# Prompt attention: the products of the first key block are issued after the third block's transposes, with three buffers for the turned exponentials

## The edit

`PT` gets three slots instead of two, and a block's slot is its running number modulo three. TensorE's order in a pair becomes, with T a block's turns, S the second head's scores and P a block's products:

- three blocks: before T0 T1 P0 S T2 P1 P2; after T0 T1 S T2 P0 P1 P2
- four blocks: before T0 T1 P0 S T2 P1 T3 P2 P3; after T0 T1 S T2 P0 P1 T3 P2 P3
- one or two blocks: the order stays as it is

```diff
+    SLOTS = 3
...
-        PT = sb(f"{tag}_PT", [P, 2, 2, 512])
+        PT = sb(f"{tag}_PT", [P, SLOTS, 2, 512])
...
-                n = z.turned(j, b) % 2
+                n = z.turned(j, b) % SLOTS
...
                 for b in range(z.ng):
                     transposes(z, j, b, 0)
                     transposes(z, j, b, 1)
-                    if b:
-                        products(z, j, b - 1)
                     if b == z.mid and nz:
                         scores(nz, 2 * nj + 1)
-                products(z, j, z.ng - 1)
+                    if b == 2 and z.ng == 4:
+                        products(z, j, 0)
+                        products(z, j, 1)
+                for b in range(2 if z.ng == 4 else 0, z.ng):
+                    products(z, j, b)
...
-                act.copy(PT[:, z.turned(j, b) % 2, 0, 0:w], tps[0][:, 0:w]).then_inc(pt_a, 1)
+                act.copy(PT[:, z.turned(j, b) % SLOTS, 0, 0:w], tps[0][:, 0:w]).then_inc(pt_a, 1)
...
-                dve.tensor_copy(PT[:, z.turned(j, b) % 2, 1, 0:w], tps[1][:, 0:w]).then_inc(pt_b, 1)
+                dve.tensor_copy(PT[:, z.turned(j, b) % SLOTS, 1, 0:w], tps[1][:, 0:w]).then_inc(pt_b, 1)
```

## The program it belongs to

```python
def block(args):
    qb, pb = args
    s = jnp.einsum('bqhd,bkhd->bhqk', qb, k, preferred_element_type=F32) * scale
    mask = k_chunk[None, :] <= (pb // CHUNK)[:, None]
    p = jax.nn.softmax(jnp.where(mask[None, None], s, -jnp.inf), axis=-1)
    return jnp.einsum('bhqk,bkhd->bqhd', p.astype(v.dtype), v)
```

## Where the time went without the edit

| | us |
|---|---|
| time, median of 3 runs | 4023.81 (4022.28 to 4023.94) |
| the profiled execution: its own time / its span | 4028.49 / 4026.7 |
| TensorE busy, whole span | 3808.2 (95%) |
| VectorE / ScalarE busy, whole span | 1751.9 / 1326.8 |
| TensorE busy in 1880 to 1960 (mostly tiles of three blocks) | 77.88 of 80 |
| TensorE busy in 2100 to 2160 (tiles of four blocks) | 59.28 of 60 |
| transposes of the exponentials (L1487), busy | 156.5 |
| products with V (L1500), busy | 151.6 |
| waits of products for VectorE's copy in 1790 to 1995 | 1.3, 5 times |

### One profiled run, no edit

How to read it: one execution, slowest core, us unless ns; L and a number is a source line. 1 busy time by engine, 2 the same in 40 slices (tenths; PEclk the granted TensorE clock), 3 DMA queues, 4 the chain that set the end, 5 groups by cost and what they waited for, 6 DMA issues and landing times. The chain is left out here.

```text
span 4026.7 us, 58820 instructions
## 1 busy us (share of the span) xinstructions
PE 3808.2 (95%) x22764; PEld 2747.6 (68%) x22764; DVE 1751.9 (44%) x4467; ACT 1326.8 (33%) x3423; POOL 165.3 (4%) x191
## 2 busy tenths in 40 slices
PE   4999999979999888999999898999999999899999
PEld 3777777759999654666666443776777667577775
DVE  1443344345555224655555223212211222399996
ACT  1111111135555223665555100212221211255553
POOL 0000000010100000000000000000000000000000
PEclk8999999989999898999999999999999999899999
DMA  7111111232210111100000554211111111333433
GB/s 280 45 52 58 44 44 52 39 103 79 65 54 22 33 31 33 36 21 16 16 11 35 189 205 157 93 68 68 63 57 68 70 66 58 157 136 125 167 125 113
DMA packets 114801, 317.24 MB, mean 79 GB/s; under 512 B 30041, under 2 KB 48393, under 8 KB 109385
## 3 DMA queue, kind: packets, MB, share of 16 engines
q1 hardware_dynamic: 111864, 288.48, 19.7%
q0 software_dynamic: 2768, 26.47, 2.2%
HBM read 205.16 MB, written 109.74 MB: 78 GB/s over the span
## 5 line engine op out<-in xcount | busy, mean ns | idle before, releaser
L2294 PE MATMUL e_p<-e_hT,w_ahead 128*128 128x128 f32 x3264 | 410.3, 276 | 3.5 <-DMA shared<-w_in_o 3.5
L2294 PEld LDWEIGHTS e_p<-e_hT,w_ahead 128*128 128x128 f32 x3264 | 388.8, 192 | 11.5 <-issue 11.5
L515 PE MATMUL a_p<-w_even,a_hT 128*128 128x512 f32 (+2 forms) x1088 | 391.9, 521 | 0.0
L499 PEld LDWEIGHTS a_p<-a_hT,w_even 128*128 128x128 f32 x3264 | 369.7, 193 | 20.6 <-issue 20.6
L499 PE MATMUL a_p<-a_hT,w_even 128*128 128x128 f32 x3264 | 369.9, 276 | 12.5 <-DVE a_hT L313 12.5
L515 PEld LDWEIGHTS a_p<-w_even,a_hT 128*128 128x128 f32 x1088 | 205.3, 190 | 174.1 <-issue 122.2
L1630 DVE TENSOR_REDUCE q_mx<-q_sps 128x1 f32<-128x512 f32 (+4 forms) x320 | 181.4, 583 | 216.8 <-PE q_sps L1471 215.8
L2148 PE MATMUL c_b<-shared,c_oc 128*128 128x512 f32 x544 | 239.6, 599 | 19.7 <-DMA c_xt<-x_prompt 19.7
L2665 PE MATMUL h_b<-h_w,h_oT 128*128 128x512 f32 x544 | 250.4, 595 | 0.0
L2252 ACT ACTIVATE e_r<-e_p 128x512 f32<-128x512 f32 x68 | 40.6, 597 | 522.5 <-PE e_p L2300 303.6
L2148 PEld LDWEIGHTS c_b<-shared,c_oc 128*128 128x128 f32 x544 | 103.1, 192 | 154.8 <-issue 147.1
(11 more groups left out here) (438 smaller groups left out, 6256.2 us busy)
## 6 DMA issues: line engine op xcount, KB each, us to landing
scr_qkg<-e_r SPq DMA_DIRECT2D x68, 512.0 KB, 2.6
h_rq<-scr_qkg SPq DMA_DIRECT2D x17, 2048.0 KB, 10.5
scr_iz<-e_r SPq DMA_DIRECT2D x34, 512.0 KB, 2.6
scr_qkv<-a_cv SPq DMA_DIRECT2D x17, 768.0 KB, 3.2
d_sc<-scr_qkv SPq DMA_DIRECT2D x17, 768.0 KB, 4.3
wa<-w_ada SPq DMA_DIRECT2D x8, 1536.0 KB, 15.0
w_ahead<-w_ada POOLq DMA_DIRECT2D x8, 1536.0 KB, 7.6
w_ahead<-w_in_o POOLq DMA_DIRECT2D x6, 2048.0 KB, 9.3
```

Source lines behind the costliest of these rows:

```text
L499: mm = pe.matmul(bank[g][:, (c % 4) * P:(c % 4 + 1) * P], w[:, k, c * P:(c + 1) * P], hT[:, p, k, :], start=k == 0, stop=k == KD - 1)
L515: mm = pe.matmul(dst[:, 0:b - a], hT[:, p, k, :], w[:, k, a:b], start=k == 0, stop=k == KD - 1)
L2294: mm = pe.matmul(bank[n % 4][:, c * P:(c + 1) * P], w[k][:, a:a + P], hT[:, p, k, :], start=k == 0, stop=k == KD - 1)
```

## On the chip

New time over old: 0.9963, so close to no change.

The changed kernel takes 4008.01 us, the median of 7 runs (4004.1 to 4011.68), against 4023.81 us (4019.93 to 4026.39, 7 runs) before: a ratio of 0.9963, 95% interval 0.9951 to 0.9975. That is 15.8 us or 0.37% less, about four times the gain that was forecast and outside the range given.

What follows compares the result with a forecast made beforehand. The prediction took TensorE to bound the kernel where the change acts. Its terms, 1.8 + 0.4 + 1.6 = 3.8 us less of 4023.8, gave 4020 us, 8 in 10 between 4015 and 4024.5.

Steps and rivals of the forecast that it cites:

- TensorE bounds the stretch: Where the change acts, TensorE is busy 59.28 of 60 us among long tiles, 77.88 of 80 among three-block tiles.
- its instructions stay the same: The diff removes no TensorE instruction, so it can win only idle time and what joining two runs of products saves.
- The wait of the last products for VectorE's copy of the turned exponentials: It vanishes: about 0.45 us in each of four nine-piece pairs, 1.8 us, plus 0.4 us in wider tiles.
- One change between kinds of work less: In all 32 pairs of three and four blocks, joining products saves an estimated 0.05 us each, 1.6 us.
- That the early scores would find their banks free: Four blocks: fourth bank wanted near 2167.2, its exponentials read out by 2166.66, so no new wait appears.
- the danger that the prediction named: Early scores reach a bank ScalarE has not finished; 0.5 us in 32 pairs, 4036 us; slower by over 0.2%: 0.03.
- The wait of 0.24 us ahead of the second turn: In four-block tiles, the 0.24 us wait ahead of the second turn stays.
- The sum: Over the kernel, 1.8 + 0.4 + 1.6 = 3.8 us less of 4023.8, some 0.1%.

## Looking back

### Why the prediction was wrong

**What set the measured outcome.** For each pair of heads TensorE turns (transposes) the exponentials, multiplies them with V (the products) and makes scores of the next pair. The new order takes one run of products out of the middle of each pair of three or four blocks, and TensorE, the bounding engine, pays for every visit to products, which use two 64-column halves of its array between work on the whole array. In a pair of fourteen pieces of 128 keys that visit cost 0.34 us (10.70 us before, 10.36 after), with no wait saved. One run of products put back between the halves of the third turn cost 0.30 us a pair and brought the kernel from 4008.0 to 4016.8 us; with the products widened to the whole array the same extra run cost 0.00 us a pair, and so did half a turn put between two banks of scores. That makes 10.9 of the 15.6 us that the pairs lost; the rest, 4.7 us net, is waits, nearly all in the tiles of three blocks.

**That TensorE bounds the stretch, and that its instructions stay the same: right.** It was busy 97 to 99% of the time there, and the 15.6 us that the pairs lost match the 15.8 us between the kernel's medians.

**The wait of the last products for VectorE's copy of the turned exponentials, 1.8 us in the nine-piece tile and 0.4 us in the wider ones: right in kind, too small in size.** Measured from start to start, the last runs of products were longer before the change than runs of as many products without a wait by 2.1 us in the nine-piece tile, near the forecast, but also by 1.4 at ten pieces, 1.1 at eleven and 1.1 at twelve, 5.6 us in all. After the change nothing of it was left. The prediction took the profile's list of waits for complete. Over the attention it shows, before and after (engine, line waited for: us, times, longest),

```profile
PE q_o L1500 <- DVE q_PT L1640: 2.6, 10, 0.3
```

```profile
PE q_o L1501 <- DVE q_PT L1643: 1.3, 5, 0.3
```

so the list gave up 1.3 us of the 5.6. The trace models a matmul's end, and a wait in the middle of a run stretches the run's length instead of showing as idle. The busy time of equal runs tells it: before the change, this row of a ten-piece pair

```profile
1845.62 1.89 PE L1500 MATMUL q_o<-q_PT,V 128*64 128x128 f32 x24
```

has 24 products printed with 1.89 us, where a fourteen-piece pair has 24 in 1.53. Nearly all of the missing 0.36 us was that wait, and it stood in the trace of before: with the scores moved early and as many runs of products as before, the same run took 1.53 us.

**One change between kinds of work less, 0.05 us a pair and 1.6 us in all: this is the step that failed.** It measured 0.34 to 0.35 us a pair. The estimate set the printed length of one run, 1.09 us for sixteen products, against a pitch of 0.06 us in a longer run; these two figures give 0.13 us, and nothing in the prediction leads from them to 0.05. From start to start two runs of sixteen took 1.03 + 1.02 us and thirty-two in one run 1.90, which already makes 0.15. The other 0.19 us did not stand in the products' rows at all but in their neighbours': turns took 0.09 us more ahead of products than ahead of scores, scores 0.10 us more behind products than behind turns. Over 31 pairs (the very last pair of the attention has no scores to move, and took 8.80 us instead of 8.52) 0.35 us makes 10.9 us.

The Trainium skill, "TensorEngine Tiling (Array Packing)", section "Tiling Modes", key properties, states that changing the tiling mode, and not just the tile, drains TensorE. The times of the runs fit it: 0.30 us for a visit to 64-column products among whole-array work, 0.00 us for the same visit with whole-array products, and 0.00 us between scores and turns.

**That the early scores would find their banks free: right with four blocks, for which it was worked out, and not always with three.** With four blocks no new wait appeared; the scores of a fourteen-piece pair took 3.01 us, less than before. With three blocks the third bank waited for its exponentials, by 0.14 us in the last pair of ten pieces and in the first three of eleven, and by 0.16 us in the last of eleven and the first three of twelve: 1.2 us in all. With half a turn put ahead of the third bank's scores those waits were gone. So the danger that the prediction named, 0.5 us in each of 32 pairs or 16 us, was real but small. The wait of 0.24 us ahead of the second turn, which was forecast to stay, stayed.

**The sum.** Forecast 2.2 + 1.6 = 3.8 us. Measured, from the traces: 10.9 us for the visits, 5.6 for the last products' waits, 0.6 for one twelve-piece pair behind which scores waited for exponentials (10.24 us before, 9.18 after; the other 0.46 us are in the other terms), minus 1.2 for the new waits of the early scores and 0.3 for the very last pair: 15.6 us.

### What to carry to other kernels

Where small products share the array's columns and alternate with whole-array work, count the visits and not only the waits: each cost about 0.3 us here, and buffering one block more, so that two blocks' products run together, saved some 10 us of 4024 without one instruction less. To price a reordering, read rows from start to start and put the neighbours of a run beside the same work elsewhere; the cost of a change lies partly in their lengths. And compare equal runs of matmuls by their length before trusting a list of waits to be complete. A slack read in one tile size holds for that size: here the exponentials were ready in time in tiles of four blocks and 0.14 to 0.16 us late in some of three.

### What the runs showed of the hardware that was not expected

- Products on two 64-column halves: 16 matmuls took 1.03 us, 24 took 1.46, 32 took 1.90, so 0.055 us each and about 0.15 us for each run as such. Entering from turns added 0.09 us and the scores behind them took 0.10 us more.
- In the kernel with early scores and as many runs of products as before, where scores stood ahead of the products (3.10 us instead of 3.01) and turns behind them (1.02 us instead of 0.97), the visit came to the same 0.30 us: 0.09 + 0.05 for the neighbours and 0.16 for two runs of 1.03 us against one of 1.90.
- The whole-array form of the products, which multiplies both heads at once and throws half of the result away, took 3.45 us for eight pieces against 1.90 in halves, and the kernel 4092.43 us in one run, beside 4022.51 us for the kernel before (the changed kernel: 4008.01). Against this form the two halves are worth far more than the visits cost.
- Half a turn between two banks of scores cost nothing: 3.98 us from the scores to the products of a fourteen-piece pair with and without it.
- A wait between two matmuls shows smaller than it is: in the first pair of nine pieces the last products waited 0.30 us by the trace, and the run was 0.51 us longer, from start to start, than as many products without a wait.
